# Layer 1's sampled queries against cached keys: one token's query and 32 keys in a partition, and cached states on the GpSimd queue

## The edit

An item is no longer a sequence but a 128-row block of (token, sequence, quarter of the keys): partition 32t + 4b + q holds token t of sequence b and, over the eight items of a group, 32 of its keys. One query tile of a group then serves all eight items. ScalarE spreads the 32 sampled query columns to 128, TensorE turns them, ScalarE copies them to `q_b`; the HBM store and the broadcast loads of queries are gone. Keys are loaded in four transfers of 128x256 an item (for group 0 each key is read for all four tokens), with five buffers, and are multiplied in place. The scores come out in another layout, so that three transposes of 128 columns a quarter become sixteen matmuls of 96 columns with a permuted identity. Layer 0's cached states and their rows are loaded and stored by the GpSimd queue rather than by SyncE's.

```diff
@@ small_events on TensorE
-                if kind in ("rq", "rk"):
-                    t = (q_t if kind == "rq" else k_t)[x]
-                    pe.wait_ge(drained, chunk0(ENTRY[kind[1], x, qd]) + 2)
+                if kind == "rq":
+                    pe.wait_ge(q_spread_done, 4 * NG_SSM + 3 * qd + x + 1)
                     for c in range(2):
-                        m = nc.tensor.transpose(M[0:NS, c * P:(c + 1) * P], t[:, c, SEQ:R], ident[:])
+                        m = nc.tensor.transpose(M[:, c * P:(c + 1) * P], q_spread[:, c], ident[:])
...
                 elif kind == "ss":
                     pe.wait_ge(item_done, 24 * (qd + 1))
-                    for g in range(3):
-                        m = nc.tensor.transpose(M[:, g * P:(g + 1) * P], sc_t[:, g], ident[:])
+                    for k in range(4):
+                        rows = turned_ident[:, NS * k:NS * k + NS]
+                        if qd == 0:
+                            pe.wait_ge(const_set, 5)
+                        for h in range(4):
+                            m = nc.tensor.matmul(M[NS * h:NS * h + NS, 0:384].rearrange("p (g k i) -> p g k i", g=3, k=4)[:, :, k], rows,
+                                                 sc_t[:].rearrange("p g (h i) -> p g h i", h=4)[:, :, h], start=True, stop=True)
@@ ScalarE
+            def spread_q(qd, g):
+
+                wait(act, row_stored, 16 * (3 * qd + min(g, 1)))
+                act.wait_ge(drained, chunk0(ENTRY["q", g, qd]) + 2)
+                for c in range(2):
+                    z = nc.scalar.activation(q_spread[:, c].rearrange("p (t b k) -> p t b k", t=NT, b=NB),
+                                             q_t[g][:, c, SEQ:R].rearrange("p (b t o) -> p t b o", t=NT, o=1).to_broadcast([P, NT, NB, 4]),
+                                             ACT.Copy)
+                z.then_inc(q_spread_done, 1)
...
-                if kind in ("rq", "rk"):
-                    seq = 6 * qd + {("rq", 0): 0, ("rk", 0): 1, ("rq", 1): 2, ("rq", 2): 3, ("rk", 1): 4, ("rk", 2): 5}[kind, x]
-                    wait(act, row_stored, 16 * seq)
+                if kind == "rq":
+                    wait(act, item_mul, 8 * (3 * qd + x - 1))
+                    nc.scalar.activation(q_b[:, (3 * qd + x) % 2], M[:, 0:2 * P], ACT.Copy).then_inc(small_done, 1)
+                elif kind == "rk":
+                    wait(act, row_stored, 16 * (3 * qd + x))
                     nc.scalar.activation(row1[:], M[0:NS, 0:2 * P], ACT.Copy).then_inc(small_done, 1)
@@ SyncE
             def load_item(n, qd, g, b):
 
                 cols = slice(256 * qd, 256 * qd + 256)
-                sp.wait_ge(row_stored, 16 * (6 * qd + (0, 2, 3)[g] + 1))
-                wait(sp, item_done, n - 2)
-                rows = q_rows(qd, g)[b * NT:(b + 1) * NT].rearrange("t f -> (t f)")
-                sp.dma_start(uqs[n % 3].rearrange("p t f -> p (t f)"),
-                             rows.rearrange("(o f) -> o f", o=1).to_broadcast([P, NT * 256])).then_inc(item_in[n % 3], 16)
-                wait(sp, item_mul, n - 1)
-                src = a[f"dil{g}_k"][b].rearrange("(i r) f -> i r f", r=DIL[g])
-                w = NT if g else 1
-                sp.dma_start(uk[:, n % 2, 0:w], src[:, 0:w, cols]).then_inc(item_in[n % 3], 16)
+                wait(sp, item_done, n - N_KEYS + 1)
+                rows = a[f"dil{g}_k"].rearrange("b (q i r) f -> i r (b q) f", q=4, r=DIL[g])
+                for i in range(4):
+                    src = rows[4 * b + i, 0:NT if g else 1, :, cols]
+                    if g == 0:
+                        src = src.to_broadcast([NT, NS, 256])
+                    sp.dma_start(uks[n % N_KEYS][:, i], src).then_inc(item_in[n % N_KEYS], 16)
@@ SyncE, layer 0's MLP: cached_states(n) and its calls are gone
@@ VectorE, item_out
-                nc.vector.tensor_reduce(sc_t[:, g].rearrange("p (h n) -> p h n", n=NS)[:, :, b * NT:(b + 1) * NT].rearrange("p h t -> p t h"),
-                                        uqs[n % 3].rearrange("p t (h e) -> p t h e", e=HEAD_DIM), AX.X,
+                nc.vector.tensor_reduce(sc_t[:, g].rearrange("p (h i) -> p i h", h=4)[:, 4 * b:4 * b + 4],
+                                        uks[n % N_KEYS].rearrange("p i (h e) -> p i h e", e=HEAD_DIM), AX.X,
                                         ALU.add).then_inc(item_done, 1)
@@ GpSimd
+            def load_state(m):
+
+                pool.wait_ge(c1_in, 16 * (24 + m))
+                pool.dma_start(hs_r[:, m % N_HS].rearrange("p h e -> p (h e)"), a["h0"][m // NB][:, m % NB]).then_inc(c1_in, 16)
...
+            for m in range(N_HS - 1):
+                load_state(m)
+            for m in range(N_ITEMS):
+                wait(pool, hs_out, 16 * m)
+                if m + N_HS - 1 < N_ITEMS:
+                    load_state(m + N_HS - 1)
+                pool.wait_ge(state_done, 4 * NG_SSM + m + 1)
+                pool.dma_start(o["ssm_s"][m // NB][:, m % NB], hs_r[:, m % N_HS].rearrange("p h e -> p (h e)")).then_inc(hs_out, 16)
...
                 for n, qd, g, b in ITEM_AT.get(z, ()):
-                    pool.wait_ge(item_in[n % 3], 32 * (n // 3 + 1))
-                    k = uk[:, n % 2] if g else uk[:, n % 2, 0:1].to_broadcast([P, NT, 2 * P])
-                    nc.gpsimd.tensor_tensor(uqs[n % 3], uqs[n % 3], k, ALU.mult).then_inc(item_mul, 1)
+                    if b == 0:
+                        pool.wait_ge(small_done, NTH["rq", qd, g] + 1)
+                    pool.wait_ge(item_in[n % N_KEYS], IN_BEFORE[n % N_KEYS] + 64 * (n // N_KEYS + 1))
+                    rows = q_b[:, (3 * qd + g) % 2:(3 * qd + g) % 2 + 1].to_broadcast([P, 4, 2 * P])
+                    nc.gpsimd.tensor_tensor(uks[n % N_KEYS], uks[n % N_KEYS], rows, ALU.mult).then_inc(item_mul, 1)
```

More of the change, by code:

```diff
@@ L256 @@
 N_HS = 5
[L257 to L260, removed]
 DIL = (1, 4, 16)
@@ L388 @@
             ITEM_AT.setdefault(_b + _s + _i * _n // 8, []).append((24 * _qd + 8 * _g + _i, _qd, _g, _i))
+N_KEYS = 5
+IN_BEFORE = [0, 0, 0] + [16 * len(range(n, len(SSD), 3)) for n in range(2)]
 def build(nc, a, o, scratch):
@@ L424, in build @@
         U0 = pos
+        turned_ident = ones
         xbc = at("xbc", pos, [P, XC, R]); pos += XC * ROW
@@ L525, in build @@
         pt1 = over_a("pt1", [P, 4, P])
-        row1 = over_a("row1", [NS, 2 * P])
+        q_spread = over_a("q_spread", [P, 2, P])
+        row1 = q_spread[0:NS].rearrange("p c n -> p (c n)")
         st1 = over_a("st1", [P, 2, 2, 2, 16])
@@ L537, in build @@
         uk = over_a("uk", [P, 2, NT, 2 * P])
-        uqs = [uq[:, 0], uq[:, 1], uq2[:]]
+        uks = [uk[:, 0], uk[:, 1], uq[:, 0], uq[:, 1], uq2[:]]
         vs = [over_a("vs0", [P, 4, 2 * P])]
@@ L543, in build @@
         sp_n = over_a("sp_n", [3 * NS, P])
+        q_b = over_a("q_b", [P, 2, 2 * P])
         sms1 = eps_col[:, 4:8]
@@ L578, in build @@
             vs.append(at(f"vs{2 + n}", A0 + 4096 * n, [P, 4, 2 * P]))
-        vs += [uk[:, 0], uk[:, 1], *uqs]
+        vs += uks
         q = pos
@@ L647, in build @@
         z_silu = sem("z_silu")
+        q_spread_done = z_silu
         gated = sem("gated")
@@ L682, in build @@
         vn_stored = sem("vn_stored")
-        item_in = [sem(f"item_in{n}") for n in range(3)]
+        heads_in = [sem(f"heads_in{n}") for n in range(3)]
+        item_in = [sem("item_in0"), sem("item_in1"), sem("item_in2"), heads_in[0], heads_in[1]]
         item_mul = sem("item_mul")
@@ L703, in build @@
         a_row_done = sem("a_row_done")
-        heads_in = [sem(f"heads_in{n}") for n in range(3)]
         hs_in = sem("hs_in")
@@ L780, in rows_stored @@
             eng.wait_ge(v_stored[2], 64 * 4)
[L781 to L786, removed]
+            eng.wait_ge(row_stored, 16 * 12)
         def pad_rows(g):
@@ L983, in body @@
                                 sp.dma_start(w_raw[:, s], src).then_inc(w_loaded[s], 16)
[L984 to L1008, removed]
+                turns(sp, 4, body)
             mlp_loads(0)
@@ L1046, in load_v @@
                     sp.wait_ge(mm_done, chunk0(ENTRY["o", 0, 2]))
-                elif RING[U] < 12:
-                    sp.wait_ge(item_mul, 96)
                 else:
-                    sp.wait_ge(item_done, 96)
+                    sp.wait_ge(item_done, 96 - (95 - (RING[U] - 10)) % N_KEYS)
                 src = a[f"dil{g}_v"][4 * half:4 * half + 4].rearrange("b (i r) f -> r i b f", r=DIL[g])[t, :, :, cols]
@@ L1055, in _ @@
             load_odd(1)
-            for n in range(NG["mlp0"], NG["mlp0"] + 5):
-                cached_states(n)
             sp.wait_ge(hs_out, 16 * N_ITEMS)
@@ L1432, in body @@
                         if lay == 0 and j == 0 and i == 0:
-                            act.wait_ge(x_in, 16 * 10)
+                            act.wait_ge(c1_in, 16 * 7)
                             lo = slice(2 * NS, 3 * NS)
@@ L1495, in small_out @@
                 M = mp[:, 3]
-                if kind in ("rq", "rk"):
```

(47 more changed lines are left out.)

## What the kernel has to compute

```python
DIL_PATTERNS = ((128, 1), (512, 4), (2048, 16))
def window_attn_sample(q, k_cat, v_cat, n_past, dil, slopes, sink):
    t_len, n_kv, n_g, dh = q.shape[1:]
    steps = jnp.arange(WIN_STEPS + 1)
    idx = n_past + jnp.arange(t_len)[:, None] - dil * steps[None, :]
    valid = idx >= 0
    idx = jnp.maximum(idx, 0)
    kg = k_cat[:, idx]
    vg = v_cat[:, idx]
    scores = jnp.einsum('btkgd,btjkd->btkgj', q, kg) * dh ** -0.5
    bias = -(slopes.reshape(n_kv, n_g)[:, :, None] * (steps * dil))
    scores = jnp.where(valid[None, :, None, None, :], scores + bias, -jnp.inf)
    p, lse = softmax_lse(scores, sink)
    o = jnp.einsum('btkgj,btjkd->btkgd', p, vg)
    return o, lse
# layer 0, per sampled sequence and head: h_last = h0 * decay + sum_t b_t (x_t dt_t)
```

## Where the time went without the edit

| | |
|---|---|
| time, median of 3 | 2334.58 us (2334.07 to 2336.56) |
| profiled execution, its own time | 2342.32 us |
| its span | 2340.5 us |
| PE busy | 2187.3 us, 93% |
| DVE / ACT / POOL busy | 1353.4 / 753.3 / 398.4 us |
| DMA moved | 529.93 MB, mean 226 GB/s |
| queue q1 (hardware) | 281600 packets, 334.41 MB, 43.9% of 16 engines |
| chain that ended last | PE 66%, DVE 9%, issue 9%, DMA 7%, ACT 4%, POOL 3% |
| of it, DMA uk<-in_dil_k | 4% |

### Its profile

The page is one execution under the profiler, slowest core; times in us unless marked ns, Lnnn a source line. Parts: engine busy times, 40 slices in busy tenths (PEclk is TensorE's granted clock), DMA queues, the critical chain, the costliest instruction groups (busy, mean ns, idle before and its releaser), DMA issues.

```text
span 2340.5 us, 41784 instructions
## 1 busy us (share of the span) xinstructions
PE 2187.3 (93%) x17594; PEld 2063.2 (88%) x17594; DVE 1353.4 (58%) x2069; ACT 753.3 (32%) x1430; POOL 398.4 (17%) x267
## 2 busy tenths in 40 slices
PE   8998999988899899999998998999999879999997
PEld 7988788877789899999998987887897769999997
DVE  5786567666545655546566565475665646344343
ACT  4333445564443221212223323323322233122221
POOL 1000111011211000000055354154344400000000
PEclk9998999989999999999999999999999889999999
DMA  5343555455468799898578678479568936777874
GB/s 174 146 151 129 159 169 177 159 177 177 156 213 279 264 322 317 276 330 296 181 247 283 194 262 287 147 246 320 169 212 294 318 117 214 269 263 260 270 252 182
DMA packets 293105, 529.93 MB, mean 226 GB/s; under 512 B 19008, under 2 KB 255664, under 8 KB 289584
## 3 DMA queue, kind: packets, MB, share of 16 engines
q1 hardware_dynamic: 281600, 334.41, 43.9%
q10 hardware_dynamic: 5888, 177.91, 20.8%
q0 software_dynamic: 5440, 15.08, 1.8%
HBM read 493.26 MB, written 211.26 MB: 301 GB/s over the span
## 4 chain that ended last, share of the span: by engine, by line
PE 66%; DVE 9%; issue 9%; DMA 7%; ACT 4%; POOL 3%; SPq 0%; ACTq 0%; DVEq 0%; POOLq 0%
PE gp L2453 33%; PE gp L3026 14%; PE gp L2598 5%; DMA uk<-in_dil_k 4%; PE gp L2808 3%; DVE cacc L1682 2%; POOL uq L3132 2%; DMA vs<-in_dil_v 2%; PE mp L2901 2%; PE mp L2976 1%; POOL at_f L3092 1%; ACT w_hi L1086 1%; DVE sc_t L2257 1%; PE mp L2880 1%; PE mp L2869 1%
## 5 line engine op out<-in xcount | busy, mean ns | idle before, releaser
L3026 PE MATMUL gp<-a_hi,w_hi 128*128 128x272 f32 x1152 | 351.0, 306 | 2.0 <-DVE q_t L2183 2.0
L2453 PE MATMUL gp<-a_hi,w_hi 128*128 128x272 f32 x1456 | 307.7, 293 | 29.4 <-DVE cin L1671 10.9
L3026 PE MATMUL gp<-a_lo,w_hi 128*128 128x272 f32 x1152 | 335.0, 292 | 0.0
L3026 PE MATMUL gp<-a_hi,w_lo 128*128 128x272 f32 x1152 | 334.0, 291 | 0.0
L3132 POOL TENSOR_TENSOR uq<-uq,uk 128x1024 f32<-128x1024 f32 x96 | 263.6, 2750 | 281.8 <-DMA uk<-in_dil_k 281.5
L2453 PE MATMUL gp<-a_lo,w_hi 128*128 128x272 f32 x1456 | 303.6, 290 | 0.0
L2453 PE MATMUL gp<-a_hi,w_lo 128*128 128x272 f32 x1456 | 302.6, 289 | 0.0
L2453 PEld LDWEIGHTS gp<-a_hi,w_hi 128*128 128x128 f32 x1456 | 233.5, 191 | 33.6 <-DVE cin L1671 12.6
L3026 PEld LDWEIGHTS gp<-a_hi,w_hi 128*128 128x128 f32 x1152 | 220.2, 192 | 27.3 <-issue 23.8
L2453 PEld LDWEIGHTS gp<-a_hi,w_lo 128*128 128x128 f32 x1456 | 231.4, 191 | 0.0
L2453 PEld LDWEIGHTS gp<-a_lo,w_hi 128*128 128x128 f32 x1456 | 229.7, 191 | 0.0
(11 more groups left out here) (399 smaller groups left out, 4131.0 us busy)
## 6 DMA issues: line engine op xcount, KB each, us to landing
out_dil_ks<-in_dil_k ACTq DMA_DIRECT2D x32, 2044.0 KB
out_dil_vs<-in_dil_v ACTq DMA_DIRECT2D x32, 2044.0 KB
uq<-tmp_rows SPq DMA_DIRECT2D x96, 512.0 KB, 6.2
w_raw<-in_odd_w_in SPq DMA_DIRECT2D x36, 1024.0 KB, 8.4
vs<-in_dil_v SPq DMA_DIRECT2D x67, 512.0 KB, 7.1
w_raw<-in_w_up SPq DMA_DIRECT2D x32, 1024.0 KB, 8.3
w_raw<-in_w_down SPq DMA_DIRECT2D x32, 1024.0 KB, 8.0
uk<-in_dil_k SPq DMA_DIRECT2D x64, 512.0 KB, 7.2
```

Of the source, the lines that this page charges most:

```text
L2453: m = nc.tensor.matmul(gp[:, c, h, 0:HALF], w[:, sl, k, c * P:(c + 1) * P], x[:, k, h * HALF:(h + 1) * HALF], start=n < 2, stop=n >= 46)
L3026: m = nc.tensor.matmul(out, w[:, k, n * P:(n + 1) * P], x[:, k, h * HALF:(h + 1) * HALF], start=k == 0 and j == 0, stop=k == last_k and j ...
```

## Expected

The prediction took TensorE to bound the stage. From 2334.6 us it took 30 us of returned waits and clock, added 11 us for matmuls and 1 us for ScalarE's copies: about 2317 us, between 2296 and 2338.

## Measured

The kernel now needs 5.8% more time.

The changed kernel takes 2471.32 us (median of 4, 2470.74 to 2472.05) against 2334.32 us: 1.0578 times the kernel before, 95% interval 1.0562 to 1.0593. It is 137 us slower, where 17 us faster was forecast.

A forecast was written before the change was run, and what follows sets the result against it.

The forecast's parts named there:

- 38 MB less: DMA traffic: broadcast query loads go, group 0's keys grow fourfold, so about 38 MB less is moved in all.
- five buffers that run ahead: Layer 1's item loads: five buffers let loads run ahead, part of the case for 30 us back.
- waits for values and exponentials that shrink by 18 us: TensorE in layer 1's mixer: 11 us of the wait for values and 7 us of that for exponentials return.
- TensorE's own order of work: Rival, layer 1: idle time from attention-piece order, 4 us returns, matmuls add 14.2 us, about 2345 us; slower 0.16 overall.
- the mechanism of the prediction: Layer 1's mixer: fewer bytes and loads running ahead shorten TensorE's waits for cached values and exponentials.
- the 17 us of the sum: Whole kernel: net gain forecast from 2334.6 - 30 + 11 + 1, about 2317 us.
- The sixteen matmuls for three transposes in each quarter: TensorE, layer 1: 52 more at 0.273 us, an upper bound, cost 14.2 us; taken as 11 us.
- The cached states on GpSimd's queue: Layer 0's MLP: taken as neutral, since loads run four ahead and GpSimd is idle there.

## Afterwards

### Why the prediction was wrong

**The main cause.** 2317 us was forecast and 2471 us measured. The change writes the key loads with a source of 4 tokens x 32 rows x 256 elements, so that the outermost dimension is 4, and each of the 384 loads ran on 4 of the 16 DMA engines. With the same bytes in as many loads, cut so that the outermost dimension is 32, the kernel took 2312.2 us instead of 2471.3 us; with the order of the two outer dimensions swapped, 32 x 4, it took 2307.1 us. In the kernel before, the query load written as 4 x 32 copies of the same rows, a change of nothing else, took it from 2337 to 2621 us, and as 8 x 16 copies to 2480 us. The number of packets on the queue tells the engines: cutting 384 loads into 768 with the same data brought 16 packets for each added load, and the number fell by 12 for every transfer with 4 outermost and by 8 for every one with 8 outermost.

The Trainium skill, DMA: Bandwidth & Descriptors, section "Why a DMA increments its semaphore by 16 and not by 1", says so: a transfer is split over the largest number of engines up to 16 that divides the slowest dimension, other than 1, of both sides. By that rule the 128 partitions of the destination and the 4 tokens of the source give 4; the packet counts here agree in every case (4 engines with 4 outermost, 8 with 8, 16 with 16 and with 32). The same page of the Trainium skill warns in "Rules for kernel authors" of a leading zero-stride broadcast, which is the form of group 0's loads here.

**How it reached the end.** A load of 128 KB on four engines took 1.31 us, 100 GB/s, and SyncE's queue took the next issue no sooner: the median issue rose from 0.43 us to 1.31 us for keys, and from 0.50 to 1.29 us for the weights, whose code is unchanged. An item, one product of keys and queries with its four key loads, thus took four such issues, 5.2 us. The 24 items of a quarter of the heads (126 us) with 18 loads of values and 10 of weights (36 us) come to some 162 us, an estimate from the medians, of the 228 us that a quarter took (a third of the time from the first quarter's turned scores, at 1316.6 us, to the last one's, at 1999.8 us; 191 us in the kernel before). The issue of keys alone is 11% of the chain of work that ended last, some 270 us; before, SyncE's queue had no share in it. Weights, values and keys all came late: TensorE's wait for values went from 14.5 to 51.5 us, ScalarE's for weights from 13.3 to 62.0 us. TensorE also ran slower in what it did: it was idle for 13 to 16 us of each 60 us in which items run, where it had been idle for 6 to 8 us, its granted clock there fell from 0.94 to 0.97 to 0.86 to 0.89, and its busy time rose by 43 us (2187.3 to 2230.3 us); with the same matmuls and the loads cut with 32 outermost it was 2178.2 us. The DMA engines were meanwhile only 50 to 55% busy.

**The step that failed.** The prediction counted a load by its bytes: 38 MB less, five buffers that run ahead, and so waits for values and exponentials that shrink by 18 us. It never gave the new loads a rate, and so put the cost of their shape at nothing. That term measured 159 us. The prediction named TensorE's own order of work as the strongest way to the other side, at 2345 us, and no way at all in which the loads themselves become slower. In place of the 18 us returned, TensorE's wait for values grew by 37 us and its wait for exponentials by 12 us (14.2 to 26.4 us). The row was there to start from: the stretches with 290 to 314 GB/s at 84 to 93% busy engines showed a stage that needed nearly all engines, and a load that can use a quarter of them had to be asked about.

**What was right.** With the loads on 16 engines the mechanism of the prediction appears. The wait for values (14.5 us) is gone from TensorE's waits, and that for exponentials fell from 14.2 to 5.6 us: 14.5 and 8.6 us came back where 11 and 7 us were forecast. The form with 4 tokens outermost hid a gain of 25 to 29 us (2312.2 and 2307.1 us against 2337.2 and 2336.3 us), more than the 17 us of the sum. Three key buffers in place of five gave 2348.7 us and two gave 2462.9 us, with the same bytes in each, so that five buffers let the loads run ahead was the term that carries the gain. The saved 38 MB alone brought none: with three buffers the ratio to the kernel before was 1.005.

**The terms that were mis-sized.** The sixteen matmuls for three transposes in each quarter were put at 11 us, from a record of 0.273 us each. They take 0.87 us together in a quarter, 3.47 us in all against 2.06 us for the transposes, so they add 1.4 us of busy time. With three transposes in their place the time was the same within the noise (2309.6 against 2312.2 us), which alone would leave room for some us. The cached states on GpSimd's queue were called neutral; alone in the kernel before they gave 0.24% (0.06 to 0.43%), about 6 us.

**What stays open.** In the kernel before, the query load as 16 x 8 copies used 16 engines by its packets and still cost 1.3%, while 32 x 4 copies cost nothing that can be measured. And that the next issue waits for the engines of the load before it isn't shown: it is read from the equal 1.3 us of all issues, and from the same time for 128 KB at 100 GB/s. It may not be the whole rule. With the query load of the kernel before as 4 x 32 copies, 512 KB each, the median issue of these loads was 1.20 us and not the 5 us that 512 KB take at that rate, and that of the weights stayed at 0.51 us; there the loss came by late landings (8.7 to 15.4 us for a weight load). Whether an issue waits for room in a queue or for something else wasn't tried.

### What to carry to other kernels

Before a new transfer is priced by its bytes, look at the outermost dimension of its source and its destination: put one of 16 or a multiple outermost, and swap the order of loops or the order of indices in the partition for it, since here that alone was worth 160 us. (32 or 128 outermost cost nothing here; 16 outermost, tried once, still cost 1.3%.) Check it after a run by the number of packets on the queue, and by a low rate while the engines are about a quarter busy. On an in-order queue a slow transfer is paid by every user behind it, so look for the wait at those that were not changed; and count the buffers of such a loop against the run-ahead that it needs, since three in place of five here cost all that the change could gain.

### What the runs showed of the hardware that was not expected

- The number of engines of a transfer could be counted on the page of the profile: 16 packets besides the data for each of 384 added loads with 32 outermost, 12 packets fewer for each load with 4 outermost, 8 fewer with 8 outermost, with the bytes the same to 0.03 MB.
- An issue on SyncE's queue isn't of fixed length: for loads of 128 KB on 16 engines 0.43 us (four rows in each of 32 partitions) or 0.60 us (one row in each of 128 partitions, 32 x 4), on 4 engines 1.31 us, and 1.29 us for a weight load behind them. Within one kernel that has both, the median was 1.31 us with 4 outermost and 0.44 us with 32.
- 768 loads of 64 KB in place of 384 of 128 KB cost nothing (2307.4 against 2312.2 us), at 0.43 us an issue.
- Matmul records of 246 ns with 96 columns and 32 output partitions overlap so far that 32 of them, the sixteen matmuls of a quarter, took 0.87 us, 27 ns a record: here the duration of a record was no price of a matmul.
